# Casting the input weights in column blocks, and the other weights after the first stage

### What does this kernel compute?

```python
def _project(x, pos, norm1_g, w_in):
    h = _rmsnorm(x, norm1_g)
    z = h @ w_in                       # 1024 x 5632: queries, keys, values of mixers A and B, gates
    ...

def _prompt_layer(x, norm1_g, w_in, sinks, w_pa, w_pb, w_o, norm2_g, w_gu, w_down):
    qa, ka, va, qb, kb, vb, gate_a, gate_b = _project(x, pos, norm1_g, w_in)
    oa, _ = _banded_attention(qa, ka, va, sinks.reshape(N_KV_A, GROUP_A))
    for gi, (win, dil) in enumerate(DILATED_PAIRS):      # (128,1), (512,4), (2048,16)
        ...
    ob = _merge_dilated(outs, lses, x.dtype)
    y = _finish(x, oa, ob, gate_a, gate_b, w_pa, w_pb, w_o, norm2_g, w_gu, w_down)

def _finish(x, oa, ob, gate_a, gate_b, w_pa, w_pb, w_o, norm2_g, w_gu, w_down):
    m = gate_a * (oa @ w_pa) + gate_b * (ob @ w_pb)
    x = x + m @ w_o
    gu = _rmsnorm(x, norm2_g) @ w_gu
    return x + (jax.nn.silu(gu[..., :D_FF]) * gu[..., D_FF:]) @ w_down
```

### Which lines change?

The cast of w_in is made in six blocks of columns, the columns of set B1 first, and a load of a part of w_in depends on the blocks that it touches alone. The casts of the other five matrices are issued after stage 1 of the first sequence and its barrier. Cast DMAs and bulk copies are no longer waited for at barriers; loads still wait for the casts that they read.

```diff
             elif o["dma"]:
-                cur_slot_target[o["slot"]] = o["target"]
+                if not o["d2d"]:
+                    cur_slot_target[o["slot"]] = o["target"]
...
-        def dma(q, out, in_, reads, writes, final=False, bulk=False):
+        def dma(q, out, in_, reads, writes, final=False, bulk=False, d2d=False):
             P.op(q, lambda e: e.dma_start(out=out, in_=in_), reads=reads, writes=writes, dma=True,
-                 final=final, bulk=bulk)
+                 final=final, bulk=bulk, d2d=(d2d or bulk))
...
+        W_IN_BLOCKS = [(1280, 2048), (2048, 2816), (2816, 3584), (0, 1280), (3584, 4608), (4608, 5632)]
+
+        def cast_w_in():
+            for (c0, c1) in W_IN_BLOCKS:
+                k2 = "w_in_b_%d" % c0
+                dma("pool", w_in_b[:, c0:c1], w_in_d[:, c0:c1], [], [k2], d2d=True)
+            wkeys["w_in_b"] = None
...
-                dma("pool", d2[r0:r1, :], s2[r0:r1, :], [], [k2])
+                dma("pool", d2[r0:r1, :], s2[r0:r1, :], [], [k2], d2d=True)
...
-        cast_w(w_in_d, w_in_b, "w_in_b")
-        cast_w(w_pa_d, w_pa_b, "w_pa_b")
-        cast_w(w_pb_d, w_pb_b, "w_pb_b")
-        cast_w(w_o_d, w_o_b, "w_o_b")
-        cast_w(w_gu_d, w_gu_b, "w_gu_b")
-        cast_w(w_dn_d, w_dn_b, "w_dn_b")
+        cast_w_in()
+
+        def cast_rest():
+            cast_w(w_pa_d, w_pa_b, "w_pa_b")
+            cast_w(w_pb_d, w_pb_b, "w_pb_b")
+            cast_w(w_o_d, w_o_b, "w_o_b")
+            cast_w(w_gu_d, w_gu_b, "w_gu_b")
+            cast_w(w_dn_d, w_dn_b, "w_dn_b")
+
+        def wdeps(key, c0, ncols):
+            if key == "w_in_b":
+                return ["w_in_b_%d" % a for (a, b) in W_IN_BLOCKS if a < c0 + ncols and c0 < b]
+            return wkeys[key]
...
-            dma("sp", wbuf[i][:, 0:kc, 0:ncols], src, wkeys[key], ["wbuf%d" % i])
+            dma("sp", wbuf[i][:, 0:kc, 0:ncols], src, wdeps(key, c0, ncols), ["wbuf%d" % i])
...
                     stage1(s)
                     P.barrier()
+                if s == 0:
+                    cast_rest()
                 if "2" in stages:
```

More of the change, by code:

```diff
@@ L33, in __init__, with op @@
         self.ops = []
-    def op(self, eng, fn, reads=(), writes=(), dma=False, final=False, bulk=False):
+    def op(self, eng, fn, reads=(), writes=(), dma=False, final=False, bulk=False, d2d=False):
         reads = tuple(reads)
@@ L38, in op @@
         self.ops.append(dict(eng=eng, fn=fn, reads=reads, writes=writes, dma=dma,
-                             final=final, barrier=False, bulk=bulk))
+                             final=final, barrier=False, bulk=bulk, d2d=d2d))
     def barrier(self):
         self.ops.append(dict(eng=None, fn=None, reads=(), writes=(), dma=False, final=False,
-                             barrier=True, bulk=False))
+                             barrier=True, bulk=False, d2d=False))
     def emit(self):
@@ L1161, in build_program @@
                     P.barrier()
+        if "w_pa_b" not in wkeys:
+            cast_rest()
         mark("sample")
```

### What does the profiler show before the change?

One profiled execution on the slowest core, in us unless ns is written; L12 is line 12 of the kernel. 1 busy time (PEld: TensorE's weight loads), 2 busy tenths in 40 slices (PEclk: granted clock), 3 DMA queues, 4 the chain that ended last, 5 costly groups with the idle time before them and its releaser, 6 DMA issues.

```text
span 4674.9 us, 44025 instructions; the slowest of 8 cores (4571.9 to 4674.9 us)
## 1 busy us (share of the span) xinstructions
PE 3095.5 (66%) x14176; PEld 1381.3 (30%) x14412; DVE 1190.0 (25%) x1610; ACT 1162.2 (25%) x2095; POOL 320.7 (7%) x288
## 2 busy tenths in 40 slices
PE   0005785838873969697946677658848797999445
PEld 0002331213431434343423222124424343444132
DVE  0012231262210313131231232542213131322342
ACT  0022220114541212121233211125532121221211
POOL 0001100001100000000001100011100000010000
PEclk9998675656656989898968765566659898999757
DMA  9995001100013474747453002000054848444436
GB/s 114 119 139 124 30 5 62 33 5 1 1 34 115 151 182 153 180 150 183 148 145 124 14 9 81 9 2 1 1 135 140 194 144 200 138 162 131 151 88 196
DMA packets 317602, 467.05 MB, mean 100 GB/s; under 512 B 13348, under 2 KB 295236, under 8 KB 314148
## 3 DMA queue, kind: packets, MB, share of 16 engines
q1 hardware_dynamic: 298372, 402.44, 30.6%
q0 software_dynamic: 6336, 50.52, 7.3%
q10 hardware_dynamic: 12672, 11.28, 0.7%
HBM read 469.53 MB, written 151.85 MB: 133 GB/s over the span
## 4 chain that ended last, share of the span: by engine, by line
PE 59%; another core or an unknown queue 13%; DVE 9%; issue 6%; DMA 6%; ACT 5%; POOL 2%; DVEq 0%; ACTq 0%; SPq 0%; POOLq 0%
PE pbank L554 10%; PE pbank L864 7%; PE pbank L868 7%; PE pbank L883 6%; PE pbank L805 5%; PE pbank L628 3%; PE pbank L843 2%; DVE arena L769 2%; PE pbank L637 2%; PE pbank L817 2%; DVE arena L502 2%; PE pbank L641 2%; PE pbank L604 2%; PE pbank L670 2%
## 5 line engine op out<-in xcount | busy, mean ns | idle before, releaser
L554 PE MATMUL pbank<-arena 128*128 128x512 bf16 x1314 | 578.3, 598 | 196.5 <-DVE arena L496 129.1
L482 PE MATMUL pbank<-arena 128*128 128x128 bf16 (+1 forms) x792 | 87.4, 281 | 647.5 <-DVE arena L474 255.2
L468 ACT ACTIVATE arena<-arena 128x1024 bf16<-128x1024 f32 (+1 forms) x131 | 137.6, 1050 | 900.7 <-DMA arena<-xp 323.0
L864 PE MATMUL pbank<-arena 128*128 128x512 bf16 x1376 | 341.4, 389 | 14.3 <-ACT arena L485 13.0
L805 PE MATMUL pbank<-arena 128*128 128x512 bf16 x1000 | 236.3, 399 | 155.2 <-DMA arena<-w_in_b 149.4
L868 PE MATMUL pbank<-arena 128*128 128x512 bf16 x1376 | 335.9, 384 | 1.7
L554 PEld LDWEIGHTS pbank<-arena 128*128 128x128 bf16 x1344 | 153.0, 115 | 561.2 <-issue 493.9
L883 PE MATMUL pbank<-arena 128*128 128x512 bf16 x1384 | 303.9, 379 | 8.8 <-DVE arena L874 7.6
L496 DVE TENSOR_TENSOR arena<-pbank,arena 128x512 f32<-128x512 f32 x168 | 138.0, 822 | 616.7 <-ACT arena L495 566.3
L482 PEld LDWEIGHTS pbank<-arena 128*128 128x128 bf16 (+1 forms) x792 | 68.0, 126 | 670.3 <-issue 668.7
L646 ACT ACTIVATE arena<-pbank 128x512 bf16<-128x512 f32 x348 | 207.9, 598 | 228.3 <-PE pbank L641 223.5
(11 more groups left out here) (124 smaller groups left out, 3602.8 us busy)
## 6 DMA issues: line engine op xcount, KB each, us to landing
arena<-w_gu_b SPq DMA_DIRECT2D x91, 1024.0 KB, 7.6
sb<-cb SPq DMA_DIRECT2D x16, 4094.0 KB, 35.5
arena<-w_in_b SPq DMA_DIRECT2D x47, 1024.0 KB, 12.0
arena<-w_dn_b SPq DMA_DIRECT2D x36, 1024.0 KB, 7.5
arena<-w_pa_b SPq DMA_DIRECT2D x18, 1024.0 KB, 5.5
arena<-w_o_b SPq DMA_DIRECT2D x18, 1024.0 KB, 6.2
arena<-xp SPq DMA_DIRECT2D x32, 512.0 KB, 6.0
arena<-xp SPq DMA_DIRECT2D x8, 2048.0 KB, 12.3
```

Of the source, the lines that this page charges most:

```text
L482: P.op("pe", lambda e, c=c: e.transpose(pv[:, c, 0:npart], hn_ap[:, c * 128:(c + 1) * 128], ident_bf[0:npart, 0:npart]), reads=[hn_key, "i ...
L554: P.op("pe", lambda e, c8=c8: e.matmul(PB(bk) if d < 16 else PB(bk).rearrange("p (r i) -> p r i", r=4), w[:, c8, c0:c0 + 128], perm_tile(h ...
L864: P.op("pe", lambda e, c8=c8, k=k, bg=bg, wgt=wgt: e.matmul(PB(bg), wgt[:, c8, k * 128:(k + 1) * 128], actT[:, c8, :], start=(c8 == 0), st ...
```

### What were the times without the change?

| what | value |
|---|---|
| time, median of 2 runs | 4705.75 us (4651.58 to 4759.92) |
| the profiled execution, its own time | 4676.75 us |
| its span, slowest core (core 2) | 4674.9 us |
| spans of the 8 cores | 4571.9 to 4674.9 us |
| TensorE matmuls busy | 3095.5 us (66%) |
| VectorE, ScalarE, GpSimd busy | 1190.0, 1162.2, 320.7 us |
| mean granted TensorE clock of the cores | 0.763 to 0.773 of full speed |
| DMA: bytes moved, mean | 467.05 MB, 100 GB/s |

### Did it help?

New time over old: 0.9891, so faster.

The changed kernel takes 4610.2 us (median of 11 runs, 4579.35 to 4748.19) against 4678.29 us (median of 10, 4639.01 to 4847.1) for the kernel before. The ratio is 0.9891, with a 95% interval of 0.9853 to 0.9929: 1.1% faster, or 1.1% of about 4680 = 51 us, give or take 18. Some executions of either kernel run slower, with the cores of one die at a lower clock; the ratio compares the others alone, so it is not the quotient of the two medians. The profiled execution took 4594.26 us, its slowest core 4592.7 us, and the eight spans run from 4513.9 to 4592.7 us.

A forecast was written before the change was run, and what follows sets the result against it. The prediction took the DMA engines, filled by the casts, to bound the kernel until 335 us. Of 237 us won at B1's start about 100 stay, less some 10 for the clock: 4706 - 90 = 4616 us; expected 4615, range 4510 to 4715.

The forecast's parts named there:

- its sum: Whole kernel: of 237 us won at B1's start about 100 stay, less some 10 for the clock: 4706 - 90 = 4616 us.
- a load pays by its pieces: Loads beside the casts: each piece (128 rows in both loads read) waits behind a large cast piece, 26 to 27 us.
- the early landmarks: Kernel start: stage 1 over near 100 us, w_in cast by about 190, wk of B1 landed near 150 instead of 387.
- DMA work moved and not removed: Beside set B1: the other casts, some 196 us and more of saturated DMA, run until roughly 420 us.
- which load pays for it: Stage 2: B2's weights, over 200 us per load, land only as the casts end; B2 begins near 430 us.
- The term: From B1 to B2 in stage 2: of the 237 us won at B1's start about 100 us stay.
- the clock: Deduction from the gain kept at B2: a clock that falls earlier costs some 10 us.
- The way to the other side: Set B1: contiguous casts begin before wk is in, wk lands at about 410 us, the whole 25 us later, 4730 us.

### Why was the prediction right, and where its sum was not?

- **Main cause.** The 1.1% comes from small cast pieces and from barriers that let stage 2's loads go while those pieces run. Casting w_in by blocks of columns cuts its cast into single rows (the pieces: contiguous runs of bytes that are moved one by one), and beside those x, the tables, wk and wv land early: stage 1 is over at 94 us instead of about 360, the keys of B1 start at 153 us instead of 387. Most of that is lost again: the load of B1's query weights is asked for at 124 us and held until the contiguous casts of the other matrices end at 380.5 us, TensorE stands still for 147 us, and the queries start only 61 us earlier than before. With the other casts but w_pb's in rows too, the kernel took 0.9679 (0.9641 to 0.9717) of the time before. With w_in cast in whole rows again and all else as changed, the kernel took 1.0012 (0.9967 to 1.0057) of the time before; with barriers that wait for casts again, 0.9989 (0.9940 to 1.0038); without the deferral of the other casts, 0.9898 (0.9866 to 0.9930), the whole gain. So two of the three parts are needed together, and the deferral adds nothing that shows.

- **What was forecast and what came.** The prediction gave 4615 us in a range of 4510 to 4715; 4610.2 us was measured. Its gain was 90 us from 4706, 1.9%; the measured one is 1.1%, some 51 us. That the time came within 5 us is in part luck: the gain was set too large (90 us, against 51 by the ratio and 68 by the two medians), and the median that it was taken from was 28 us too high (4706 on record, 4678 with more runs). A gain of over 2% had the chance 0.47 and didn't come.

- **Right: a load pays by its pieces.** The prediction read this off two loads that took 26 and 27 us though one is 16 times larger. It held where it was tested. Beside contiguous casts 512 KB of x in 128 rows take 27 us; with w_in cast in whole rows, 512 KB of wk in 1024 rows took 223 us. The same bytes in eight times the rows took at least eight times as long (8 times 27 = 216). That 223 lies so close to 216 proves nothing more, for wk landed just as the casts ended. Where the deferred casts but w_pb's were cut into single rows too, TensorE worked 74.6 us in a stretch of 147 us in which it had stood still, at the same DMA share, and the ratio to the kernel before fell to 0.9679. The Trainium skill has a rule that would make it so, in "DMA: Bandwidth & Descriptors", section "Queues, rings and completion order": each DMA engine takes turns between the queues that have work for it, one packet at a time. The traces don't show the turns, but what they show agrees with it: GpSimd's queue moved the same 33.56 MB in 1568 packets before and in 7232 after, and c_rot landed 26 us behind c_mask before and 6 us behind it after.

- **Right: the early landmarks.** Stage 1 over near 100 us (94), wk near 150 us (153), w_in's cast through by about 190 us (174), DMA work moved and not removed: the casts end at 380 us instead of 330. The loads of stage 1 and of set B1 now run inside them, which is the likely reason.

- **Off: which load pays for it.** The sum had set B1 run through to its end and B2's weights wait for the end of the casts, with about 100 us kept: B2 beginning near 430 us instead of 530. In fact the queries' weights of B1 were already behind the contiguous casts: they were asked for at 124 us, w_in's pieces ran out at 174, the load landed by 381 us, and TensorE stood still for 147 us with all of B1's queries and attention still to do. So the keys of B2 began at 450.8 us, 70 us of work after B1's queries started at 381.2. And before the change they had begun at 514.3 us, not 530: that end of B1 was misread by 16 us. The term measures 63 us at the keys of B2 and 61 us at the queries of B1, and the 61 can be added up: before, 442.5 - 329.7 = 113 us of work lay between the end of the casts and B1's queries (the rest of x, the barrier, tables, keys, values); after, 381.2 - 380.5 = 1 us; the casts end 51 us later; 113 - 1 - 51 = 61. That the casts were set to end at 420 and not 380 us made up for part of the mistake; this too is luck.

- **Off: the clock.** 10 us were taken off for a clock that falls earlier. It did fall earlier in time: to 0.81 of full speed as a mean over the keys (0.83 before, at the same place in the work), and while TensorE stood still it read 0.50 and 0.52, the lower of its two levels (1.2 GHz). But that cost nothing that shows: from B1's queries to B2's values the kernel took 135.7 us before (442.5 to 578.2) and 133.5 us after (381.2 to 514.8), with a granted clock of 0.71 and 0.70 in the first 60 us. The lower mean of the cores, 0.741 to 0.750 against 0.763 to 0.773, goes with 172 us of standing still at the low level (25 + 147).

- **The way to the other side.** The prediction's strongest case for slower was that the contiguous casts begin before wk is in, that wk then lands at about 410 us, and that this would cost 25 us more than before. In the changed kernel wk was in at 153 us, before they began. With barriers that wait for casts the course did come: wk landed at 367 us, as the casts ended. But it cost nothing against the kernel before, which had its own stretch after the casts: 0.9989.

### What carries over to other kernels?

When bulk DMAs run beside small loads that the engines wait for, look at the size of the bulk DMA's pieces before its bytes: beside contiguous DRAM-to-DRAM casts a load of 1024 rows took over 200 us, and with these casts in row-sized pieces the loads of that kind took 118 us at most (median 61). Count the rows of each load on the path, find the last one that is still under way beside large pieces, and expect TensorE to go on only when that one lands. Moving a cast later in the program does nothing if it stands behind the same work in its queue, and a barrier that waits for background DMAs can take back what the small pieces give.

### What did the runs show of the hardware that was not expected?

- The granted clock that a stretch without matmuls shows is not always the clock of the matmuls that follow it. With barriers that wait, the 274 us between stage 1 and the keys, nearly without a matmul, read 1.00:

```profile
93.00:367.00 274.00, 0.73 (x5) 0.27 (x4) 3.47 (x1) 1.50 (x2) 5.04 (x10) 1.00 0.99 119
```

The first matmuls behind it, between 366 and 369 us, took 623 ns each (first row below). So they did in the changed kernel between 383 and 385 us (631 ns, second row), where the clock read 0.50; between 386 and 388 us the same matmuls took 379 ns (third row), where it read 1.00.

```profile
L568 PE MATMUL pbank<-arena 128*128 128x512 bf16 x6 | 2.7, 623 | 273.3 <-DMA arena<-w_in_b 273.3
L569 PE MATMUL pbank<-arena 128*128 128x512 bf16 x6 | 2.8, 631 | 0.0
L569 PE MATMUL pbank<-arena 128*128 128x512 bf16 x5 | 1.2, 379 | 0.0
```

After both waits the matmuls thus began at the pace of the lower level, whatever the stretch before had read, and the 1.00 of the long wait says nothing of the clock at its end. The fall shows as well: behind the values of B1 in the changed kernel, which end at 233.6 us, the clock read 1.00 from 234 to 238 us and 0.50 from 242 us on, with no matmul in between. So the lower mean of the changed kernel tells little about the speed of its matmuls.

- With the other casts but w_pb's in rows, the casts were through at 462 us instead of 380, 81 us later. Whether the pieces themselves cost this, or the loads and the cache copy that now move beside them, wasn't separated.
- Stores suffer like loads. With all casts but w_pb's in rows, the state stores on ScalarE's queue became the next wait, 43.9 us at the longest.
